# Turning the first attention's output inside the loop, ahead of the differential attention's norm

## The edit

The first attention's output (columns 0 to 511 of `ob`) is turned in the loop, in two rounds of four 128x128 turns at the ends of iterations 19 and 21. Each round goes to bank 1; ACT copies it to `hth` and DVE subtracts to `htl`, at the ends of their iterations 20 and 22. Behind the loop PE first does the "a" product of the first half of the columns, `branch(0, 0)`, from `hth` and `htl`, then turns the four pieces of "b", and goes on with the other three products. The banks are dealt out anew: the turned weights of "b" use bank 2, the values of "b" banks 6 and 7, gate chunks 6 to 15 alternate between banks 0 and 3 (three banks in turn before), and the branch products use banks 1, 2, 0, 3 and then 6, 7, 4, 5. The matmuls, turns and loads are the same in number.

```diff
         def gate2_bank(c):
-            return (7, 2, 3)[c % 3] if c < 6 else (7, 0, 1)[c % 3]
+            return (7, 2, 3)[c % 3] if c < 6 else (0, 3)[c % 2]
+        def t2_bank(i):
+            return 6 if steps2[i][0] == "a" else 2
+        def v2_bank(i):
+            kind, h, t = steps2[i]
+            return t if kind == "a" else 6 + t
+        A_BANK, B_BANK = 1, (4, 5, 6, 7)
+        BRANCH_BANK = ((1, 2, 0, 3), (6, 7, 4, 5))
+        TURN_A_AT = {19: 0, 21: 1}
...
# PE, gates_b
-                elif c in (7, 8):
-                    pe.wait_ge(sig["ob_ready"], c - 6)
+                elif c == 6:
+                    pe.wait_ge(sig["ob_ready"], 1)
                 else:
-                    pe.wait_ge(sig["gate2_read"], c - 2)
+                    pe.wait_ge(sig["gate2_read"], c - 2 if c < 6 else c - 1)
...
# PE
+            def turn_a(r):
+                pe.wait_ge(sig["ob_ready"], 2)
+                if r:
+                    pe.wait_ge(sig["a_split"], r)
+                for x_ in range(2):
+                    for t in range(NT):
+                        m = tr(banks[A_BANK][:, S * x_ + P * t:S * x_ + P * (t + 1)],
+                               ob[:, t, P * (2 * r + x_):P * (2 * r + x_ + 1)])
+                m.then_inc(sig["a_turned"], 1)
...
                 if i >= 3:
                     values2(i - 3)
+                if i in TURN_A_AT:
+                    turn_a(TURN_A_AT[i])
...
+            def branch(c0, x_):
+                wv = [x[:, :].rearrange("p (k n) -> p k n", n=512) for x in take(("branch", c0, x_))]
+                for j in range(4):
+                    if c0 == 0 and x_ == 0:
+                        if j == 0:
+                            pe.wait_ge(sig["a_split"], 2)
+                        elif j == 1:
+                            pe.wait_ge(sig["pT2"], n2)
+                        else:
+                            pe.wait_ge(sig["gate2_read"], 13 + j)
+                    o = banks[BRANCH_BANK[c0][j]][:, S * x_:S * (x_ + 1)]
+                    for k in range(4):
+                        if (c0, x_, j) == (0, 1, 0):
+                            pe.wait_ge(sig["b_split"], k + 1)
+                        src = (hth[k // 2], htl[k // 2]) if x_ == 0 else (xth, xtl)
+                        k_ = k % 2 if x_ == 0 else 4 + k
+                        m = three(o, wv, src, lambda w: w[:, k, P * j:P * (j + 1)], lambda x: x[:, k_, :],
+                                  k == 0, k == 3)
+                    if x_ == 1 and j < 3:
+                        m.then_inc(sig["merged"], 1)
+                m.then_inc(sig["unit_used"], 1)
+
+            branch(0, 0)
             for t in range(NT):
-                for k in range(KD):
-                    if t == 0 and k == 0:
-                        pe.wait_ge(sig["ob_ready"], 4)
-                    if t == 0 and BANK_ORDER[k] in (7, 0, 1):
-                        pe.wait_ge(sig["gate2_read"], {7: 16, 0: 14, 1: 15}[BANK_ORDER[k]])
-                    m = tr(banks[BANK_ORDER[k]][:, P * t:P * (t + 1)], ob[:, t, P * k:P * (k + 1)])
+                pe.wait_ge(sig["ob_ready"], 4)
+                if t == 0:
+                    pe.wait_ge(sig["probs2"], na + 2 * (n2 - na))
+                for k in range(4):
+                    m = tr(banks[B_BANK[k]][:, P * t:P * (t + 1)], ob[:, t, WA + P * k:WA + P * (k + 1)])
                     if t == NT - 1:
-                        m.then_inc(sig["turned"], 1)
-            for c0 in range(2):
-                for x_ in range(2):
...
+                        m.then_inc(sig["b_turned"], 1)
+            branch(0, 1)
+            branch(1, 0)
+            branch(1, 1)
...
# ACT, at the end of iteration i
+                if i - 1 in TURN_A_AT:
+                    r = TURN_A_AT[i - 1]
+                    act.wait_ge(sig["a_turned"], r + 1)
+                    act.copy(flat(hth[r][:, :, :]), banks[A_BANK][:, :]).then_inc(sig["a_round"], 1)
...
# DVE, at the end of iteration i
+                if i - 1 in TURN_A_AT:
+                    r = TURN_A_AT[i - 1]
+                    dve.wait_ge(sig["a_round"], r + 1)
+                    tt(flat(htl[r][:, :, :]), banks[A_BANK][:, :], flat(hth[r][:, :, :]).bitcast(F32),
+                       ALU.subtract).then_inc(sig["a_split"], 1)
```

More of the change, by code:

```diff
@@ L116 @@
     "rot2", "pair_turned", "pair_dve", "scored2", "nmax2", "probs2", "mixed2", "p2_turned", "pT2", "valued2",
-    "gate2_done", "gate2_read", "gate2_sig", "ob_square", "ob_var", "ob_rstd", "ob_ready", "merged", "merge_sum", "mh_round",
+    "a_turned", "a_round", "a_split", "b_turned", "b_round", "b_split", "gate2_done", "gate2_read", "gate2_sig", "ob_square", "ob_var", "ob_rstd", "ob_ready", "merged", "merge_sum", "mh_round",
     "mg_ready", "x3_done", "out_ready",
@@ L1125, in weights_T2 @@
                     pe.wait_ge(sig["mixed2"], i - na + 1)
+                if i == na:
+                    pe.wait_ge(sig["gate2_read"], 5)
                 for x_ in range(t + 1):
-                    m = tr(banks[6][:, P * x_:P * (x_ + 1)], pb2[i % NB2][:, P * x_:P * (x_ + 1)])
+                    m = tr(banks[t2_bank(i)][:, P * x_:P * (x_ + 1)], pb2[i % NB2][:, P * x_:P * (x_ + 1)])
                 m.then_inc(sig["p2_turned"], 1)
@@ L1132, in values2 @@
                 pe.wait_ge(sig["pT2"], i + 1)
-                v, w, b0 = (va, HD, 0) if kind == "a" else (vb, 2 * HD, 2)
-                bk = b0 + t
+                v, w = (va, HD) if kind == "a" else (vb, 2 * HD)
+                bk = v2_bank(i)
                 if i == 0:
@@ L1138, in values2 @@
                 if kind == "b" and h == 0:
-                    pe.wait_ge(sig["gate2_read"], 5 + t)
+                    pe.wait_ge(sig["gate2_read"], 4)
                     pe.wait_ge(sig["slab_act"], 12)
@@ L1194, in tensor_program @@
             to_T(3, xres, 4)
-            ffn_relu(FF2, 3 * KD)
+            ffn_relu(FF2, 2 * KD)
         def scalar_program(act):
@@ L1660, in weights_T2 @@
                     act.wait_ge(sig["valued2"], i - NB2 + 1)
-                act.copy(pT2[i % NB2][:, 0:P * (t + 1)], banks[6][:, 0:P * (t + 1)]).then_inc(sig["pT2"], 1)
+                act.copy(pT2[i % NB2][:, 0:P * (t + 1)],
+                         banks[t2_bank(i)][:, 0:P * (t + 1)]).then_inc(sig["pT2"], 1)
             def values2(i):
@@ L1666, in values2 @@
                     act.wait_ge(sig["valued2"], i + 1)
-                    fn(ob[:, t, WA:2 * WA], banks[2 + t][:, :], ACT.Square).then_inc(sig["ob_square"], 1)
+                    fn(ob[:, t, WA:2 * WA], banks[v2_bank(i)][:, :], ACT.Square).then_inc(sig["ob_square"], 1)
             between = slabs_b()
@@ L1685, in scalar_program @@
                 gates_b(c)
[L1688 to L1691, removed]
+            for k in range(4):
+                act.wait_ge(sig["b_turned"], k + 1)
+                act.copy(woven(xth, k), b_turned(k)).then_inc(sig["b_round"], 1)
             for c0 in range(2):
@@ L1700, in scalar_program, with b_turned @@
                 split_ahead(("mix", u4), 1 if u4 == 3 else 2)
-            evac_T(3, xth, None)
+            evac_T(2, xth, None)
             ffn_relu(FF2)
         def woven(x, k):
-            return x[:, k, :] if k < 4 else x[:, k, :].rearrange("p (q t) -> p t q", t=NT)
+            return x[:, 4 + k, :].rearrange("p (q t) -> p t q", t=NT)
+        def b_turned(k):
+            return banks[B_BANK[k]][:, 0:S].rearrange("p (t q) -> p t q", t=NT)
         def vector_program(dve):
@@ L2418, in values2 @@
                 if kind == "a" and h == HA - 1:
-                    bk = t
+                    bk = v2_bank(i)
                     dve.wait_ge(sig["probs2"], i + 1)
@@ L2434, in values2 @@
                     dve.wait_ge(sig["ob_rstd"], t + 1)
-                    k = own.step(tt(o, banks[2 + t][:, :].rearrange("p (h v) -> p h v", h=HB),
+                    k = own.step(tt(o, banks[v2_bank(i)][:, :].rearrange("p (h v) -> p h v", h=HB),
                                     sbv[:, t, 1, :, None].to_broadcast([P, HB, 2 * HD]), ALU.mult))
@@ L2456, in vector_program @@
                 gates_b(c)
[L2459 to L2463, removed]
+            for k in range(4):
+                dve.wait_ge(sig["b_round"], k + 1)
+                tt(woven(xtl, k), b_turned(k), woven(xth, k).bitcast(F32), ALU.subtract).then_inc(sig["b_split"], 1)
             def merge_low(c):
@@ L2473, in vector_program @@
                 for j in range(4):
-                    c, bank = 4 * c0 + j, 4 * c0 + j
+                    c, bank = 4 * c0 + j, BRANCH_BANK[c0][j]
                     fa, fb = work[:, j, 0:S], work[:, j, S:2 * S]
@@ L2521, in vector_program @@
             layer_norm(0, 4, s_ln1)
-            evac_T(3, xth, xtl, None)
+            evac_T(2, xth, xtl, None)
             ffn_relu(FF2)
```

## The program it belongs to

```python
proj = jnp.einsum("bsd,dn->bsn", u, w_in[l])
q_a, k_a, v_a, q_b, k_b, v_b, g = jnp.split(proj, splits, axis=-1)
o_a = chunked_relbias_attention(q_a..., k_a..., v_a..., rel_bias[l])
...
out = jnp.einsum("bhqk,bhkd->bhqd", w, vt)       # w = p1 - lam * p2, 4 heads of 128
o_b = rms_norm(out, subln_g) * (1.0 - lam_init)
gates = jax.nn.sigmoid(g + b_gate[l])
g_a, g_b = jnp.split(gates, 2, axis=-1)
merged = (g_a * jnp.einsum("bsk,kd->bsd", o_a, w_branch_a[l])
          + g_b * jnp.einsum("bsk,kd->bsd", o_b, w_branch_b[l]))
mix = jnp.einsum("bsd,de->bse", merged, w_out[l])
x = layer_norm(DEEPNORM_ALPHA * x + mix, ln1_g[l], ln1_b[l])
```

## Where the time went without the edit

| what | us |
|---|---|
| time, median of 3 runs (lowest to highest) | 1144.78 (1144.55 to 1148.06) |
| time of the profiled execution itself | 1147.44 |
| span of the profiled execution | 1145.6 |
| PE busy | 1091.6 (95% of the span) |
| PEld busy | 953.7 (83%) |
| DVE busy | 709.9 (62%) |
| ACT busy | 577.0 (50%) |
| POOL busy | 31.1 (3%) |
| share of the chain that ended last: PE, DVE, ACT, issue | 90%, 4%, 3%, 2% |

### Its profile

How to read it: one execution, slowest core, us unless ns; L and a number is a source line. 1 busy time by engine, 2 the same in 40 slices (tenths; PEclk the granted TensorE clock), 3 DMA queues, 4 the chain that set the end, 5 groups by cost and what they waited for, 6 DMA issues and landing times.

```text
span 1145.6 us, 15597 instructions
## 1 busy us (share of the span) xinstructions
PE 1091.6 (95%) x6318; PEld 953.7 (83%) x6318; DVE 709.9 (62%) x941; ACT 577.0 (50%) x825; POOL 31.1 (3%) x45
## 2 busy tenths in 40 slices
PE   5999899999999899998999999999999898999995
PEld 5998688888888899776888888897898877999995
DVE  5887764544558766764656545575566676554555
ACT  6899463444356454653634453544454424444441
POOL 1100010000000000000100000000001000000000
PEclk9999999999999899999999999999999898999998
DMA  8444556556545674002575555464333454656530
GB/s 261 144 152 160 165 175 219 184 169 199 190 141 148 177 248 151 1 1 74 183 247 184 171 196 192 140 222 146 129 129 118 140 184 147 212 169 208 177 118 37
DMA packets 128503, 183.51 MB, mean 160 GB/s; under 512 B 7680, under 2 KB 104128, under 8 KB 128304
## 3 DMA queue, kind: packets, MB, share of 16 engines
q1 hardware_dynamic: 126912, 178.08, 47.9%
q0 software_dynamic: 1232, 4.08, 1.2%
q10 hardware_dynamic: 288, 0.36, 0.1%
HBM read 181.45 MB, written 1.05 MB: 159 GB/s over the span
## 4 chain that ended last, share of the span: by engine, by line
PE 90%; DVE 4%; ACT 3%; issue 2%; DMA 1%; POOL 0%; POOLq 0%; SPq 0%; DVEq 0%; ACTq 0%
PE bank L562 85%; PE bank L565 4%; ACT whi L1214 1%; DVE wlo L1714 1%; DVE xres L1720 1%; DMA raw<-in_a_w_in 1%; ACT L1203 1%; DVE bn L2509 0%; POOL rstd L502 0%; ACT work L1203 0%; DVE o L1714 0%; DVE bank L1714 0%; DVE ob L1714 0%; DVE xtl L1714 0%; POOL sub_stat L549 0%
## 5 line engine op out<-in xcount | busy, mean ns | idle before, releaser
L1714 DVE TENSOR_TENSOR wlo<-raw,whi 128x2048 fp32r<-128x2048 f32 (+2 forms) x174 | 391.9, 2257 | 173.1 <-ACT whi L1214 171.7
L1214 ACT CAST whi<-raw 128x2048 fp32r<-128x2048 f32 (+2 forms) x174 | 326.5, 1883 | 92.9 <-PE bank L562 92.4
L562 PE MATMUL bank<-xth,whi 128*128 128x256 f32 x704 | 204.1, 290 | 3.4 <-DVE wlo L1714 2.2
L562 PE MATMUL bank<-whi,xth 128*128 128x512 f32 (+1 forms) x512 | 202.1, 399 | 2.6 <-DVE xtl L1714 2.6
L562 PE MATMUL bank<-xtl,whi 128*128 128x256 f32 x704 | 201.8, 287 | 0.0
L562 PE MATMUL bank<-xth,wlo 128*128 128x256 f32 x704 | 201.8, 287 | 0.0
L562 PE MATMUL bank<-wlo,xth 128*128 128x512 f32 (+1 forms) x512 | 197.4, 389 | 0.0
L562 PEld LDWEIGHTS bank<-xth,whi 128*128 128x128 f32 x704 | 137.9, 196 | 6.1 <-issue 2.7
L562 PE MATMUL bank<-whi,xtl 128*128 128x512 f32 (+1 forms) x512 | 139.1, 390 | 0.0
L562 PEld LDWEIGHTS bank<-xtl,whi 128*128 128x128 f32 x704 | 138.0, 196 | 0.6
L562 PEld LDWEIGHTS bank<-xth,wlo 128*128 128x128 f32 x704 | 137.7, 196 | 0.0
(11 more groups left out here) (251 smaller groups left out, 1260.5 us busy)
## 6 DMA issues: line engine op xcount, KB each, us to landing
raw<-in_ffn_w_gu SPq DMA_DIRECT2D x88, 512.0 KB, 5.1
raw<-in_w_ff SPq DMA_DIRECT2D x32, 1024.0 KB, 5.4
raw<-in_ffn_w_down SPq DMA_DIRECT2D x22, 1024.0 KB, 4.9
raw<-in_w_in SPq DMA_DIRECT2D x20, 1024.0 KB, 5.1
raw<-in_a_w_in SPq DMA_DIRECT2D x12, 1024.0 KB, 5.8
raw<-in_b_w_q SPq DMA_DIRECT2D x8, 792.0 KB, 5.7
raw<-in_a_w_out SPq DMA_DIRECT2D x6, 1024.0 KB, 5.0
raw<-in_kv_w SPq DMA_DIRECT2D x6, 1024.0 KB, 5.2
```

The costliest lines, as they stand in the source:

```text
L562: return pe.matmul(out_, lhs, rhs, start=start, stop=stop, skip_group_check=True)
L1214: act.copy(whi[u % N_SPLIT][0:np_, 0:n], raw[u % N_RAW][0:np_, 0:n]).then_inc(sig["rounded"], 1)
L1714: return dve.tensor_tensor(out_, x, y, op)
```

## On the chip

New time over old: 0.9952, so close to no change.

Over 19 runs of each, the kernel before took 1147.55 us (median) and the changed kernel 1141.75 us. The ratio is 0.9952, with a 95% interval of 0.9942 to 0.9962: 5.5 us less, between 4.4 and 6.7. The forecast was 1138.7 us with 1136.4 to 1141.6; the time lies 0.15 us above that range.

A forecast was written before the change was run, and what follows sets the result against it. PE limits the loop; behind it PE's turns are held up by DVE. With the added costs counted, the second branch product starts near 895.5 instead of 901.6 us: 6.1 us less, 1138.7 us, 8 in 10 between 1136.4 and 1141.6.

The forecast's parts named there:

- 6.1 us would go: Behind the loop: the second branch product starts near 895.5 us instead of 901.6, and what follows on PE moves along.
- the eight turns moved into the loop: In the loop: eight turns moved there add 0.9 us, at 0.11 us each.
- the wait of gate chunk 6 for its bank: In the loop: gate chunk 6 waits for the first output's bank, adding 0.3 us.
- the wait of the last chunk: Last gate chunk: it waits about 0.9 us for the read ending at 882.9, swallowed by the later wait for DVE.
- the third and fourth quarters of the first branch product: Behind the loop: they need banks 0 and 3, which DVE reads late, and run from 891.1 to 893.9 us.
- ScalarE's and VectorE's split of the second product's first piece: After the eight turns ending at 894.8 us: the split takes 0.7 us more, so the second product starts near 895.5.
- the first product of before: Kernel before, behind the loop: starts at 894.11 us, 18 matmuls in 4 us at half clock, ends at about 901.6.
- the clock would hold through the holes left: PE behind the loop: holes of 1 to 2 us are left, and the clock is expected to hold through them.
- the time of the kernel before: Whole kernel: the base of 1144.78 us from which the 6.1 us were taken to give 1138.7 us.
- a gain of over 0.3%: Whole kernel: faster by over 0.3% was given 0.87, within 0.3% 0.10, slower by over 0.3% 0.03.
- The strongest way to a loss: In the loop: ten late gate chunks each wait about 1 us for a bank; 10 us lost, 1148.7 us; slower 0.03.
- a product that runs while VectorE works on the norm: Behind the loop: the 5.7 us first branch product fills PE's hole, its first two quarters running while DVE is busy.

## Review

### Why the prediction was right about the gain and wrong about the time

The main cause of the outcome: before, PE lost 9.4 us between its last gate chunk and the second branch product. 5.4 us of it were waits (2.3 us for the differential attention's norm, 2.3 us for VectorE's late read of the gate banks, 0.8 us between the last turn and the first product), and 3.7 us were lost to half clock behind them. The turns of the first attention's output inside the loop leave PE a branch product of 5.8 us whose inputs depend on none of that; only its second half waits, 0.96 us, for two banks that VectorE reads late. It fills the hole, and the granted clock stays at 1.00. The stretch became 6.05 us shorter in the traces, and the kernel 5.5 us faster (4.4 to 6.7).

Point by point:

- The prediction said that 6.1 us would go. Right: 6.05 us in the traces, from the turns of loop iteration 17, ahead of all that the change touches, to the end of the product with `w_out`; and 6.1 lies inside the interval of the timed runs. Most of its terms hold too: the eight turns moved into the loop cost 0.88 us (0.9 forecast), the wait of gate chunk 6 for its bank 0.41 (0.3), the wait of the last chunk 0.95 (0.9). With both traces set to the same time at iteration 17, the third and fourth quarters of the first branch product, which need the two banks that VectorE reads late, start at 891.2 us (891.1). Two terms were too small by 0.3 to 0.4 us. ScalarE's and VectorE's split of the second product's first piece takes 1.0 us from the last turn's end and not 0.7, so that product starts at 895.9 and not at 895.5. And the first product of before ended at 902.0 and not at 901.6 (the forecast's own sum gives 901.5), since 21 of its 48 matmuls ran at half clock and not 18. That the two cancel is luck.
- It said that the clock would hold through the holes left. Right: 1.00 throughout, with waits of 0.82, 0.96 and 0.70 us.
- The step that failed is the time of the kernel before, from which the 6.1 us were taken. The prediction took 1144.78 us, the median of three runs, two of which lay at the lowest of what this kernel does; over 19 runs its median is 1147.55 us (1144.55 to 1151.26). 1147.55 - 6.1 is 1141.45, and 1141.75 was measured. These low times go with the clock: in another 19 runs of the kernel before, the four that took 1144.3 to 1144.8 us had a mean granted clock of 0.985 to 0.987, one of 1146.9 us had 0.983, and the fourteen of 1147.1 to 1150.7 us had 0.979 or 0.980. The range left 2.9 us above its centre, for a base that is 2.8 us higher. The profiled execution's own time, 1147.44 us, stood in the same table and pointed to the higher base.
- It gave 0.87 to a gain of over 0.3%: it is 0.48%, with an interval of 0.38 to 0.58%. The strongest way to a loss that it named, ten gate chunks that each wait 1 us for one of two banks, did not come: the loop from iteration 17 to 23 grew by 1.2 us, of which 0.88 are the turns.
- It described the gain as a product that runs while VectorE works on the norm. That the gain needs this order was not so: with the product put behind the turns of the differential output the ratio was 0.9945 (0.9923 to 0.9967), and the stretch from iteration 17 to the end of the product with `w_out` took 84.81 us, against 85.45 in the changed kernel and 91.50 before.
- How much is clock and how much is waiting it did not say. With 36 matmuls that nobody reads put into the hole of the kernel before, and nothing else, the clock stayed at 1.00 and the kernel took 2.75 us less (0.9 to 4.5). With VectorE's gate reads ahead of its weight split, also in the kernel before, the clock still fell to 0.50 and the timed gain was 1.4 us (2.9 less to 0.1 more). Neither part alone gives the whole. No run has the new banks without the turns in the loop; their cost shows in the trace (the waits of 0.41 and 0.95 us), and whether they gain anything by themselves is not shown.

### What to carry to other kernels

A wait of the tensor engine can cost more than its own length. Here two waits of 2.3 us with only three turns between them were followed by 3.7 us lost to half clock, while waits of 0.7 to 1.5 us, in the changed kernel and with the unread matmuls, left the clock at 1.00. So read the granted clock of the stretch after a wait before pricing it. Where a stage waits for two inputs and one is ready early, prepare the early one inside the loop ahead, so that there is ready work when the loop ends; in which of the holes it is put mattered little here. Forecast a difference from the trace, and for an absolute time take the scatter of the kernel's own runs into the range: here three runs put the base 2.8 us too low.

### What the runs showed of the hardware

Giving the engine useless work made the kernel faster: 36 matmuls of 128x256 ahead of and among the turns, 2.75 us less, because the 13 turns behind them took 1.64 us instead of 3.04 and the first 21 matmuls of the product behind 0.12 us each instead of 0.215. The Trainium skill, "TensorE: Matmul & The Clock Gate", section "Back-to-back issue gap", gives the gap of a single matmul in isolation as its columns divided by the clock, plus 2.5 ns at full clock; for 256 columns that makes an estimate of 0.213 and 0.109 us. The trace agrees at half clock; at full clock it shows 0.12.

The scatter of the runs goes with the clock as well. Among the 19 runs of the changed kernel the spans go from 1138.1 us at a mean granted clock of 0.989 to 1144.3 us at 0.982. The same work elsewhere in the program differs between executions: the piece of 84 matmuls that follows a quiet stretch near 527 us took 20.90 us in the trace of before (with the mean clock at 0.980) and 19.33 us in that with the extra matmuls (0.989), long before these begin; the granted clock from 526.7 to 548 us was 0.92 in the one and 1.00 in the other:

```profile
526.72 20.90 PE bank L562 x84
```

```profile
526.67 19.33 PE bank L562 x84
```

So the traces are compared from a mark near the change, and not by their spans.
